# The feed-forward layer of a two-block model: both weights in one interleaved stream, the output summed in four PSUM banks

## The chip, the cores and the metric

The kernel runs on all 8 cores of one Trainium2 chip. The cores do not exchange data: each computes the whole first block for all 256 tokens and then its own 32 tokens of the second block. The metric is the device time in microseconds (us) of the slowest core. Engines are named as the profile names them: PE (TensorE matmul), PEld (its weight loads), ACT (ScalarE), DVE (VectorE), POOL (GpSimd) and SP (SyncE, here the engine that issues the weight transfers). A granted clock of 1.00 in the profile is TensorE at 2.4 GHz, 0.50 is 1.2 GHz.

## The reference

The model is a first block (attention, gated mixing and a feed-forward layer with square-relu) and a second one (state-space and convolution mixing, then an expert layer with gathered rows). The change touches only the feed-forward layer of the first block and what stands around it:

```
h = rmsnorm(x, norm_pre_ffn[l])
f = jnp.square(jax.nn.relu(h @ w_ff1[l])) @ w_ff2[l]
x = x + rmsnorm(f, norm_post_ffn[l])
```

Here `x` is 256 tokens x 1024, `w_ff1` is 1024 x 4096, `w_ff2` is 4096 x 1024, all float32. The norm after the layer needs the sum of squares over all 1024 outputs of a token, so nothing behind it can start before the last output of `f` is there.

## The kernel before, in words

**Units.** Everything is held transposed: features on the 128 partitions, the 256 tokens along the free dimension. All weights of the first block arrive as a stream of 105 units of 128 x 1024 floats (512 KB): `STREAM`, line 68. Unit numbers are fixed, `U_F1` = 29 to 60 for the first weight of the feed-forward layer, `U_F2` = 61 to 92 for the second, `U_XB` = 93 to 104 for the input weight of the second block. SP loads a unit into one of four `raw` slots (`load`, line 352), ACT makes its high half in fp32r (`hi_to`, line 967, the copy is line 973) and DVE the low half (`lo_to`, line 1338, line 1344), both in one of three slots of `W`. ACT may make the high half of unit u only when PE has finished unit u-3 (the semaphore `unit`), and SP may load unit u only when the low half of u-4 is made. The engines run their programs in the order written out by hand; there is no scheduler.

**A unit on PE** is 24 matmuls of 128 x 128 weights on 256 columns: 8 tiles, each as high x high, high x low, low x high (`three`, lines 427 to 431). A unit of the first weight makes one tile of 128 hidden features from all 8 tiles of `h` (`h_unit`, line 440). Two units make a group, which fills one PSUM bank (`f1_bank`, line 343).

**The first weight** (lines 681 to 690) goes through 16 groups. DVE applies relu and the norm's scale to a group (`f_relu`, line 1533, instruction line 1538) into one of three `FT` buffers, ACT squares it (line 1159) and copies it into `F1H` (line 1161), DVE subtracts to get `F1L` (`f_low`, line 1530). In DVE's program `f_low` of group g-1 stands right behind `f_relu` of group g, and `f_relu` of g stands behind the conversion of both units that PE uses two units later. `F1H` and `F1L` hold all 32 hidden tiles (2 x 32 KB of each partition).

**The second weight** (lines 691 to 703) is laid out by output tile: output tile j takes the four units 61+4j to 64+4j and goes over all 32 hidden tiles into half a bank (`f2_bank`, line 344). Two tiles are a pair. When a pair is done, ACT squares it and writes it times the norm's gain to `Y` (lines 1182 to 1186) and DVE adds the squares (`sum_pair`, lines 1557 and 1558), while PE goes on with the next pair. So only the fourth pair's square, its addition and then the column sum on PE (`tile_sum`, line 704) stand behind the last matmul.

**Behind it** come, one after the other: the root on ACT (line 1187), the reciprocal on DVE (line 1562), the addition to `X` in five steps (`add_normed`, line 1507), the high parts `XH` on ACT (`raw_high`, line 1189) and low parts `XL` on DVE (`raw_low`, line 1565, instruction line 1385), and the first two units of the next weight on PE (`first_pair`, line 711). Dummy matmuls (`keep_warm`, line 422) run between the column sum and `first_pair`.

**Early tiles.** The second block's weights go through a ring. Its first nine places are `DEEP`. Eight of them are free during the feed-forward layer and are loaded by SP at every second unit from unit 42 on (line 396); the ninth lies over `F1L` and is loaded only when the layer is done (lines 404 and 405, issued at line 379).

Of the kernel before, what the change touches and what calls it, by code (L numbers as in the profile page):

```python
# [67 lines left out]
STREAM = [("w_in", 17), ("w_kv", 4), ("w_out", 8), ("w_ff1", 32), ("w_ff2", 32), ("w_xb", 12)]  # L68
U_QK, U_FV, U_GU, U_MQ, U_KM, U_VM, U_WO, U_F1, U_F2, U_XB, NU = 0, 6, 12, 15, 17, 19, 21, 29, 61, 93, 105
NRAW, NSLOT = 4, 3  # L70

# [9 lines left out]
NEARLY = 8  # L81
# [41 lines left out]
def build(nc, io, out_d):  # L123
    ctx = ExitStack()
    with ctx:
# [75 lines left out]
        F1H, F1L = (tensor(P1b, n, [128, 32, 256], F32R) for n in ("F1H", "F1L"))  # L201
# [141 lines left out]
        f1_bank = lambda g: (6 + g) % 8  # L343
        f2_bank = lambda j: (6 + j) % 8
# [6 lines left out]
        def sync_program(e):  # L351
# [6 lines left out]
            def load_own(u):  # L358


                if u < NEARLY:
                    e.wait_ge(s["unit"], U_F1)
                elif u < NDEEP:
                    e.wait_ge(s["unit"], U_XB)
# [18 lines left out]
            for u in range(NU):  # L383
# [34 lines left out]
        def tensor_program(e):  # L418
# [262 lines left out]
            for m in range(32):  # L681
                g = m // 2
                if g >= 8 and m % 2 == 0:
                    e.wait_ge(s["f_relu"], g - 7)
                if m == 0:
                    first_pair(U_F1, [ps[f1_bank(0)][:, half(n)] for n in range(2)], 2, XH, XL)
                elif m > 1:
                    h_unit(U_F1 + m, ps[f1_bank(g)][:, half(m)], C256)
                if m == 2:
                    tile_sum(5, SQ1, 4)  # L690
            for j in range(8):
                b = f2_bank(j // 2)
                if j % 2 == 0:
                    e.wait_ge(s["f_relu"], 9 + j // 2)
                for q in range(4):
                    u = U_F2 + 4 * j + q
                    weights(u)
                    for k in range(8):
                        if j == 0 and k % 2 == 0:
                            e.wait_ge(s["f_lo"], (q * 8 + k) // 2 + 1)  # L700
                        t = three(ps[b][:, half(j)], slot(u, slice(k * 128, k * 128 + 128)),
                                  (F1H[:, q * 8 + k, :], F1L[:, q * 8 + k, :]), q == 0 and k == 0, q == 3 and k == 7)
                    t.then_inc(s["unit"], 1)
            tile_sum(4, SQ1, 5, 2)
# [251 lines left out]
        def scalar_program(e):  # L956
# [200 lines left out]
            def f_square(g):  # L1157
# [3 lines left out]
                e.activation(flat(F1H[:, 2 * g:2 * g + 2, :]), FT[:, g % 3, :], ACT.Copy).then_inc(s["f_hi"], 1)  # L1161
# [5 lines left out]
            for m in range(32):  # L1167
                hi_to(U_F1 + m + 3)
                if m == 3:
                    root(N_PFF, 5, 256, 1.0 / 1024, eps6)  # L1170
                if m % 2 and m > 1:
                    f_square(m // 2 - 1)
            f_square(15)
            for j in range(8):
                if j == 2:

                    e.wait_ge(s["ws"], 2)
                    e.wait_ge(s["unit"], U_F2)
                    e.activation(XH[:, :, 0:N_META], METAS[:, :, :], ACT.Copy).then_inc(s["meta_h"], 1)
                for q in range(4):  # L1180
                    hi_to(U_F2 + 4 * j + q + 3)
                if j % 2:
                    p = ps[f2_bank(j // 2)]
# [151 lines left out]
        def vector_program(e):  # L1335
# [208 lines left out]
            for m in range(32):  # L1544
# [3 lines left out]
                if m == 3:  # L1548
                    inverse(N_PFF, 256)
# [601 lines left out]
```

## Time and profile before

| | us |
|---|---|
| median of 3 runs (lowest, highest) | 627.43 (624.51, 628.96) |
| the profiled execution, its own time | 619.94 |
| its span on the slowest core (core 0) | 618.1 |
| spans of the 8 cores | 608.8 to 618.1 |
| PE busy on core 0, share of the span | 85% |
| DVE, ACT, POOL busy | 57%, 42%, 18% |

The profile is of one execution, 7.5 us below the median of the timed runs and 1.8 us longer than its own span; costs below come from its rows and are differences, so they are added to either. Times in the rows are us from the start of the span on core 0. In a timeline row the first number is the start, the second the time from the first start to the last end of the merged instructions, `xN` how many they are, and the bracket how long the engine stood idle before and what released it. Matmuls overlap in the rows (each is shown with 0.28 us, but one starts every 0.12 us), so the distance between starts is the rate. The feed-forward layer lies between 163.67 (first matmul) and 348.89 (last matmul's end).

### The profile page before, as it was taken

What the parts mean: (1) busy time and instruction counts of PE and PEld (TensorE: products, weight loads), DVE (VectorE), ACT (ScalarE), POOL (GpSimd) and SP (SyncE); (2) the same over time, 40 slices, a digit from 0 to 9 for tenths busy, and PEclk for the clock granted to TensorE, in tenths of its full rate; (3) what the DMA queues carried; (4) which work ended last, traced back from release to release, by engine and by line L of the source; (5) the groups of instructions that cost most, each with busy time, mean ns of one, the idle gap of its engine ahead of it and who ended that gap; (6) DMA issues with size and microseconds to landing.
All of it is one profiled execution on the core that took longest, in us unless ns stands there. A gap on an engine that the chain in (4) does not pass through costs nothing.

```text
span 618.1 us, 9194 instructions; the slowest of 8 cores (608.8 to 618.1 us)
## 1 busy us (share of the span) xinstructions
PE 530.6 (86%) x3699; PEld 420.8 (68%) x3699; DVE 352.7 (57%) x626; ACT 260.8 (42%) x435; POOL 111.1 (18%) x111
## 2 busy tenths in 40 slices
PE   7999999999899999999999798999999914445545
PEld 3899877786699999999999498956893312000000
DVE  3976665553976666644545798415933435935333
ACT  5649654455656555644443563424520203020003
POOL 0100000000000000000000123156400067677600
PEclk9997999999999999999999998998768855565568
DMA  8764322233168885676556354699648769999991
GB/s 272 261 204 139 103 69 68 73 132 104 34 188 290 247 295 186 183 212 184 194 171 204 99 174 137 179 333 340 238 125 261 270 182 325 328 334 327 328 317 41
DMA packets 35468, 125.97 MB, mean 204 GB/s; under 512 B 4226, under 2 KB 5122, under 8 KB 35298
## 3 DMA queue, kind: packets, MB, share of 16 engines
q1 hardware_dynamic: 25778, 91.14, 46.1%
q0 software_dynamic: 9216, 33.56, 16.7%
q8 instruction: 29, 0.48, 0.3%
q10 hardware_dynamic: 432, 0.69, 0.3%
q14 instruction: 13, 0.11, 0.1%
HBM read 125.24 MB, written 0.13 MB: 203 GB/s over the span
## 4 chain that ended last, share of the span: by engine, by line
PE 61%; DVE 12%; issue 11%; DMA 9%; POOL 3%; ACT 2%; DVEq 0%; SPq 0%; POOLq 0%; ACTq 0%
PE ps L429 13%; PE ps L431 13%; PE ps L430 13%; DMA spare<-in_w_up,plain 4%; DMA DEEP<-in_w_up,plain 3%; PE ps L819 2%; PE ps L617 2%; PE ps L738 2%; DVE plain L1588 1%; DMA raw<-in_w_in 1%; PE ps L472 1%; DVE W L1344 1%; PE ps L829 1%; DMA DEEP<-in_w_down,plain 1%; POOL DEEP L2004 1%
## 5 line engine op out<-in xcount | busy, mean ns | idle before, releaser
L1344 DVE TENSOR_TENSOR W<-raw,W 128x1024 fp32r<-128x1024 f32 x101 | 122.8, 1223 | 94.1 <-ACT W L973 94.1
L973 ACT ACTIVATE W<-raw 128x1024 fp32r<-128x1024 f32 x105 | 110.1, 1055 | 80.3 <-PE ps L431 63.6
L429 PE MATMUL ps<-XH,W 128*128 128x256 f32 (+1 forms) x360 | 104.2, 289 | 2.5 <-DVE W L1344 2.4
L430 PE MATMUL ps<-XL,W 128*128 128x256 f32 (+1 forms) x360 | 103.5, 287 | 0.0
L431 PE MATMUL ps<-XH,W 128*128 128x256 f32 (+1 forms) x360 | 102.8, 286 | 0.0
L429 PEld LDWEIGHTS ps<-XH,W 128*128 128x128 f32 x360 | 69.2, 192 | 3.5 <-issue 2.6
L429 PE MATMUL ps<-F1H,W 128*128 128x256 f32 x256 | 71.5, 279 | 0.0
L430 PE MATMUL ps<-F1L,W 128*128 128x256 f32 x256 | 71.5, 279 | 0.0
L431 PE MATMUL ps<-F1H,W 128*128 128x256 f32 x256 | 71.5, 279 | 0.0
L431 PEld LDWEIGHTS ps<-XH,W 128*128 128x128 f32 x360 | 69.6, 193 | 0.0
L430 PEld LDWEIGHTS ps<-XL,W 128*128 128x128 f32 x360 | 69.4, 193 | 0.0
L1923 POOL MEMSET plain<- 128x36 f32 x1 | 0.1, 137 | 327.8 <-DVE X L1518 327.8
L430 PEld LDWEIGHTS ps<-F1L,W 128*128 128x128 f32 x256 | 48.1, 188 | 0.0
L431 PEld LDWEIGHTS ps<-F1H,W 128*128 128x128 f32 x256 | 48.1, 188 | 0.0
L429 PEld LDWEIGHTS ps<-F1H,W 128*128 128x128 f32 x256 | 48.1, 188 | 0.0
L944 PE MATMUL ps<-spare,plain 128*32 128x512 f32 x68 | 24.8, 947 | 23.5 <-DMA spare<-in_w_up,plain 15.5
L944 PE MATMUL ps<-DEEP,plain 128*32 128x512 f32 x60 | 23.2, 1041 | 25.0 <-DMA DEEP<-in_w_up,plain 17.7
L1319 ACT ACTIVATE plain<-plain,small 128x2 f32<-128x2 f32 x16 | 4.6, 295 | 77.4 <-DVE raw L1840 43.7
L944 PEld LDWEIGHTS ps<-DEEP,plain 128*32 128x32 f32 x60 | 3.1, 139 | 45.5 <-issue 29.4
L944 PEld LDWEIGHTS ps<-spare,plain 128*32 128x32 f32 x68 | 3.3, 132 | 42.6 <-issue 32.2
L1840 DVE SCALAR_TENSOR_TENSOR DEEP<-DEEP,late 128x1024 f32<-128x1024 f32 x16 | 19.0, 1222 | 23.4 <-DMA DEEP<-in_w_down,plain 23.4
L1840 DVE SCALAR_TENSOR_TENSOR raw<-raw,late 128x1024 f32<-128x1024 f32 x16 | 19.0, 1222 | 21.3 <-DMA raw<-in_w_down,plain 21.3
(319 smaller groups left out, 1102.2 us busy)
## 6 DMA issues: line engine op xcount, KB each, us to landing
raw<-in_w_ff SPq DMA_DIRECT2D x64, 512.0 KB, 4.2
DEEP<-in_w_own SPq DMA_DIRECT2D x32, 512.0 KB, 9.8
spare<-in_w_own SPq DMA_DIRECT2D x18, 512.0 KB, 12.3
raw<-in_w_in SPq DMA_DIRECT2D x17, 512.0 KB, 6.9
raw<-in_w_xb SPq DMA_DIRECT2D x12, 512.0 KB, 4.3
raw<-in_w_own SPq DMA_DIRECT2D x12, 512.0 KB, 7.8
raw<-in_w_out SPq DMA_DIRECT2D x8, 512.0 KB, 3.5
raw<-in_w_kv SPq DMA_DIRECT2D x4, 512.0 KB, 3.6
```

Source lines behind the costliest of these rows:

```text
L429: e.matmul(out, wh, xh, start=first, stop=False, skip_group_check=shared)
L430: e.matmul(out, wh, xl, start=False, stop=False, skip_group_check=shared)
L431: return e.matmul(out, wl, xh, start=False, stop=last, skip_group_check=shared)
L472: e.matmul(outs[n], wh, xh[:, k, 0:n_cols], start=first, stop=False, skip_group_check=True)
L617: t = e.matmul(ps[o][lo:lo + 64, i * 128:i * 128 + 128], src[:, q, h * 64:h * 64 + 64], PT[:, n % 4, q * 128:q * 128 + 128], start=q == 0, ...
L738: t = e.matmul(out if x.shape[2] == WIDE else wide(out), ring(u)[:, k * 128:k * 128 + 128], moving, start=k == 0, stop=k == 7)
L819: t = e.matmul(ps[banks[half_]][at:at + m, :], x, ring(own_number(u))[:, 512 * half_:512 * half_ + 512], start=c < places, stop=c >= n - p ...
L829: t = e.matmul(out if src is GFOLD else wide(out), src[:, 128 * m:128 * m + 128], sum_parts, start=True, stop=True)
L944: t = e.matmul(ps[(3, 5)[half_]][at:at + OWN, :], A[:, i % (2 * BATCH), :], ring(up_slot(i))[:, 512 * half_:512 * half_ + 512], start=i < ...
L973: e.activation(parts_at(u)[0], source(u), ACT.Copy).then_inc(s["hi"], 1)
L1344: e.tensor_tensor(low_, source(u), high_, ALU.subtract).then_inc(s["lo"], 1)
L1840: e.scalar_tensor_tensor(ring(down_slot(i)), ring(down_slot(i)), 1.0, XREP, ALU.mult, ALU.mult, accum_out=HS[:, i:i + 1]).then_inc(s["u_do ...
```

## The change

The two weights become one stream of 64 units in the order of the table `FFN`: groups 0, 1, 2 of the first weight ("up"), then in turn the second weight's rows for group g-3 ("down") and the first weight's group g, and at the end the rows for groups 13, 14 and 15. A down unit holds the 128 rows of one hidden tile for all 8 output tiles (`w_ff2` as it lies in memory). PE adds each unit into all 8 output tiles, which stay in banks 0 to 3 from the first group to the last; up groups go through banks 6, 7, 4, 5. `F1H` and `F1L` keep 6 tiles in place of 32. The last group (`ffn_last`) goes by output tile with both of its units, and signals pairs 0, 1, 2 as they are done; units 91 and 92 are signalled at its last output tile. Squares, gains and additions of all four pairs now stand behind the loop. `DEEP`'s nine places are all loaded during the layer, one at every third unit, and SP no longer loads the ninth behind it. Unit numbers 29 to 92 and everything outside the layer stay. In the diff the first loop over `FFN` behind `ffn_last` is ACT's, the second DVE's.

```
+STREAM = [("w_in", 17), ("w_kv", 4), ("w_out", 8), ("w_ff", 64), ("w_xb", 12)]
+FFN = [("up", 0), ("up", 1), ("up", 2)]
+for _g in range(3, GROUPS_FF):
+    FFN += [("down", _g - 3), ("up", _g)]
+FFN += [("down", GROUPS_FF - 3), ("down", GROUPS_FF - 2), ("down", GROUPS_FF - 1)]
...
-                if u >= U_F1 + 12 and n_own < NEARLY and u % 2 == 0:
+                if u >= U_F + 12 and n_own < NDEEP and u % 3 == 0:
                     load_own(n_own)
...
-                    for n_own in range(NEARLY, NDEEP):
-                        load_own(n_own)
...
+            def ffn_part(g, n, j, first, last):
+                return three(ps[j // 2][:, half(j)], slot(AT_FF["down", g] + n, slice(j * 128, j * 128 + 128)),
+                             (F1H[:, 2 * (g % 3) + n, :], F1L[:, 2 * (g % 3) + n, :]), first, last, True)
+            def ffn_down(g):
+                if g == 0:
+                    e.wait_ge(s["yg"], 4)
+                e.wait_ge(s["f_lo"], g + 1)
+                for n in range(2):
+                    weights(AT_FF["down", g] + n)
+                    for j in range(8):
+                        t = ffn_part(g, n, j, g == 0 and n == 0 and j % 2 == 0, False)
                     t.then_inc(s["unit"], 1)
+            def ffn_last(g):
+                e.wait_ge(s["f_lo"], g + 1)
+                weights(AT_FF["down", g])
+                weights(AT_FF["down", g] + 1)
+                for j in range(8):
+                    for n in range(2):
+                        t = ffn_part(g, n, j, False, n == 1)
+                        if j == 7:
+                            t.then_inc(s["unit"], 1)
+                    if j in (1, 3, 5):
+                        t.then_inc(s["wo"], 1)
...
+            for b, (kind, g) in enumerate(FFN):
+                hi_to(U_F + 2 * b + 3)
...
+                hi_to(U_F + 2 * b + 4)
...
+                if b and FFN[b - 1][0] == "up":
+                    f_square(FFN[b - 1][1])
+            for j in range(4):
+                if j < 3:
+                    e.wait_ge(s["wo"], 4 + j)
+                else:
+                    e.wait_ge(s["unit"], U_XB)
+                square(SQ1[:, 2 * j:2 * j + 2, 0:256], pair(ps[j][:, :]))
+                if j < 2:
+                    weighted(j, j, "post_ffn")
+            weighted(2, 2, "post_ffn")
+            weighted(3, 3, "post_ffn")
...
+            for b, (kind, g) in enumerate(FFN):
+                lo_to(U_F + 2 * b + 3)
...
+                if (kind, g) == ("down", GROUPS_FF - 2):
+                    f_low(GROUPS_FF - 1)
+                lo_to(U_F + 2 * b + 4)
...
+                if b and FFN[b - 1][0] == "up":
+                    f_relu(FFN[b - 1][1])
+            for i in range(1, 4):
+                sum_pair(4, i, SQ1, SQ_FF)
```

Three places of the order are shown. Line numbers of the changed program are higher by some 30 on ACT and DVE and by 4 on PE: `three` is lines 433 to 435, `hi_to`'s copy line 1000, `lo_to`'s line 1376.

PE, behind the third group (units 33 and 34 into bank 4), in the changed program:

```order
L433 MATMUL ps4<-XH,W 128x256
L434 MATMUL ps4<-XL,W 128x256
L435 MATMUL ps4<-XH,W 128x256
L433 MATMUL ps0<-F1H,W 128x256
L434 MATMUL ps0<-F1L,W 128x256
L435 MATMUL ps0<-F1H,W 128x256
L433 MATMUL ps0<-F1H,W 128x256
L434 MATMUL ps0<-F1L,W 128x256
L435 MATMUL ps0<-F1H,W 128x256
L433 MATMUL ps1<-F1H,W 128x256
```

The matmuls that read hidden tiles of group 0 stand here at once; before, units 35 and 36 of the first weight stood here and the first matmul on `F1H` came 26 units later.

ACT, from the last hidden group to the root of the norm, before:

```order
L973 ACTIVATE W<-raw 128x1024 x8
L980 ACTIVATE plain1<-ps0 128x2x256
L1142 ACTIVATE plain1<-ps0,vec 128x256 x2
L973 ACTIVATE W<-raw 128x1024 x8
L980 ACTIVATE plain1<-ps1 128x2x256
L1142 ACTIVATE plain1<-ps1,vec 128x256 x2
L987 ACTIVATE RSI<-ps4,cst 128x256
```

and in the changed program:

```order
L1000 ACTIVATE W<-raw 128x1024 x3
L1007 ACTIVATE plain1<-ps0 128x2x256
L1169 ACTIVATE plain1<-ps0,vec 128x256 x2
L1007 ACTIVATE plain1<-ps1 128x2x256
L1169 ACTIVATE plain1<-ps1,vec 128x256 x2
L1007 ACTIVATE plain1<-ps2 128x2x256
L1007 ACTIVATE plain1<-ps3 128x2x256
L1169 ACTIVATE plain1<-ps2,vec 128x256 x2
L1169 ACTIVATE plain1<-ps3,vec 128x256 x2
L1014 ACTIVATE RSI<-ps4,cst 128x256
```

Before, eight conversions of weights stood ahead of each pair's square; now all four squares stand in one row, behind the conversion of units 92, 93 and 94.

DVE at the same place, in the changed program:

```order
L1562 TENSOR_TENSOR F1L<-plain1,F1H 128x512
L1376 TENSOR_TENSOR W<-raw,W 128x1024 x3
L1410 TENSOR_TENSOR plain1<-plain1 128x2x256 x3
L1591 TENSOR_TENSOR XL<-METAS,XH 128x8x16
L1381 RECIPROCAL RSI<-RSI 128x256
```

The three additions of squares stand together; before, two of them stood between conversions (behind 18 and 8 of them) and one at the end.

## Rows read from the trace of the kernel before

**Rows 1.** Windows: busy us (count) of PE, PEld, DVE, ACT, POOL, PEclk, DMA, GB/s.

```profile
175.00:260.00 85.00, 85.00 (x716) 84.95 (x715) 56.28 (x62) 47.57 (x59) 0.00 (x0) 1.00 0.73 237
260.00:348.90 88.90, 88.87 (x762) 88.67 (x760) 42.36 (x38) 39.39 (x46) 0.00 (x0) 1.00 0.62 189
350.28:357.80 7.52, 5.90 (x17) 2.08 (x18) 5.96 (x11) 2.27 (x5) 0.00 (x0) 1.00 0.14 51
152.00:163.67 11.67, 10.71 (x57) 5.72 (x56) 7.33 (x11) 8.80 (x19) 0.00 (x0) 1.00 0.16 52
13.00:19.90 6.90, 6.12 (x28) 6.12 (x29) 6.15 (x10) 5.04 (x9) 0.00 (x0) 0.51 0.97 309
381.70:385.10 3.40, 3.40 (x17) 3.40 (x16) 2.90 (x6) 0.12 (x1) 0.00 (x0) 0.50 0.71 275
400.00:440.00 40.00, 40.00 (x272) 28.25 (x271) 17.53 (x41) 16.16 (x29) 21.87 (x24) 1.00 1.01 332
```

**Rows 2.** Chain of waits, end of the layer: start us, us, engine, tile, line.

```profile
348.76 0.13 PE ps L431
...
349.54 0.70 DVE plain L1378
350.28 1.15 PE ps L437 x4
...
358.79 4.97 DVE XL L1385 x8
```

**Rows 3.** Timeline of DVE, third group and a later one.

```profile
183.22 2.36 DVE L1344 TENSOR_TENSOR W<-raw,W 128x1024 fp32r<-128x1024 f32 x2 [2.31 <-ACT W L973]
185.50 0.68 DVE L1538 SCALAR_TENSOR_TENSOR plain<-ps,RSI 128x512 f32<-128x512 f32 x1
186.10 0.68 DVE L1530 TENSOR_TENSOR F1L<-plain,F1H 128x512 fp32r<-128x512 f32 x1
...
253.65 0.68 DVE L1530 TENSOR_TENSOR F1L<-plain,F1H 128x512 fp32r<-128x512 f32 x1
```

**Rows 4.** Timeline of PE where the fourth group begins.

```profile
184.93 0.28 PE L429 MATMUL ps<-XH,W 128*128 128x256 f32 x1
```

**Rows 5.** Timeline of ACT, second conversions of two groups and of later units.

```profile
250.81 1.06 ACT L973 ACTIVATE W<-raw 128x1024 fp32r<-128x1024 f32 x1 [0.51 <-PE ps L431]
...
256.52 1.06 ACT L973 ACTIVATE W<-raw 128x1024 fp32r<-128x1024 f32 x1 [0.51 <-PE ps L431]
...
340.57 1.06 ACT L973 ACTIVATE W<-raw 128x1024 fp32r<-128x1024 f32 x1 [1.74 <-PE ps L431]
...
346.17 1.06 ACT L973 ACTIVATE W<-raw 128x1024 fp32r<-128x1024 f32 x1 [1.74 <-PE ps L431]
```

**Rows 6.** Timelines of ACT and DVE behind the attention's output weight.

```profile
154.93 2.04 ACT L980 ACTIVATE plain<-ps 128x512 f32<-128x512 f32 x4
156.83 1.59 ACT L1142 ACTIVATE plain<-ps,vec 128x256 f32<-128x256 f32 x4
...
156.02 2.29 DVE L1378 TENSOR_TENSOR plain<-plain 128x512 f32<-128x512 f32 x3 [1.26 <-ACT plain L980]
```

**Rows 7.** Timeline of PE, matmuls that end a wait.

```profile
13.78 0.58 PE L472 MATMUL ps<-MXH,W 128*128 128x256 f32 x1 [4.94 <-DVE W L1344]
...
380.26 0.36 PE L429 MATMUL ps<-XH,W 128*128 128x272 f32 x1 [2.38 <-DVE W L1344]
```

**Rows 8.** Timeline of PE: units of one half bank, then of eight half banks.

```profile
30.18 0.28 PE L429 MATMUL ps<-MXH,W 128*128 128x256 f32 x1
...
32.56 0.28 PE L431 MATMUL ps<-MXH,W 128*128 128x256 f32 x1
...
153.59 0.28 PE L429 MATMUL ps<-MXH,W 128*128 128x256 f32 x1
...
155.97 0.28 PE L431 MATMUL ps<-MXH,W 128*128 128x256 f32 x1
```

**Rows 9.** Timeline of SP: the ninth early tile.

```profile
359.19 0.43 SPq L379 DMA_DIRECT2D DEEP<-in_w_own  x1
```

More of the change, by code:

```diff
@@ L200, in build @@
         P1b = stack()
-        F1H, F1L = (tensor(P1b, n, [128, 32, 256], F32R) for n in ("F1H", "F1L"))
+        F1H, F1L = (tensor(P1b, n, [128, 6, 256], F32R) for n in ("F1H", "F1L"))
         P1b.close()
@@ L678, in tensor_program, with ffn_up @@
             keep_warm(5, WARM_FFN, 256)
[L681 to L702, printed above, removed]
-                    t.then_inc(s["unit"], 1)
+            def ffn_up(g):
+                if g >= 4:
+                    e.wait_ge(s["f_relu"], g - 3)
+                if g == 3:
+                    e.wait_ge(s["rs"], N_PFF)
+                outs = [ps[up_bank(g)][:, half(n)] for n in range(2)]
+                if g == 0:
+                    first_pair(AT_FF["up", 0], outs, 2, XH, XL)
+                    return
+                for n in range(2):
+                    h_unit(AT_FF["up", g] + n, outs[n], C256)
+                    if g == 1 and n == 0:
+                        tile_sum(5, SQ1, 4)
@@ L704, in tensor_program @@
+            ffn_last(GROUPS_FF - 1)
             tile_sum(4, SQ1, 5, 2)
@@ L1160, in f_square @@
                 e.wait_ge(s["f_sq"], g + 1)
-                e.activation(flat(F1H[:, 2 * g:2 * g + 2, :]), FT[:, g % 3, :], ACT.Copy).then_inc(s["f_hi"], 1)
+                if g >= 3:
+                    e.wait_ge(s["unit"], AT_FF["down", g - 3] + 2)
+                e.activation(flat(F1H[:, 2 * (g % 3):2 * (g % 3) + 2, :]), FT[:, g % 3, :], ACT.Copy).then_inc(s["f_hi"], 1)
             e.wait_ge(s["unit"], U_MQ + 2)
@@ L1166, in scalar_program @@
                 square(SQ1[:, c:c + 2, 0:256], X[:, c:c + 2, :])
[L1167 to L1186 removed]
+            for b, (kind, g) in enumerate(FFN):
+                hi_to(U_F + 2 * b + 3)
+                if (kind, g) == ("down", GROUPS_FF - 2):
+                    e.wait_ge(s["ws"], 2)
+                    e.wait_ge(s["unit"], AT_FF["up", GROUPS_FF - 1] + 2)
+                    e.activation(XH[:, :, 0:N_META], METAS[:, :, :], ACT.Copy).then_inc(s["meta_h"], 1)
+                hi_to(U_F + 2 * b + 4)
+                if b == 1:
+                    root(N_PFF, 5, 256, 1.0 / 1024, eps6)
+                if b and FFN[b - 1][0] == "up":
[10 more added lines that the diff above has]
+            weighted(3, 3, "post_ffn")
             root(N_FF, 4, 256, 1.0 / 1024, eps6)
@@ L1542, in f_relu @@
                     f_low(g - 1)
-            for m in range(32):
-                lo_to(U_F1 + m + 3)
-                if m == 0:
+            for b, (kind, g) in enumerate(FFN):
+                lo_to(U_F + 2 * b + 3)
+                if b == 0:
                     sum_tiles(3, SQ1, SQ_PFF)
-                if m == 3:
+                if (kind, g) == ("down", GROUPS_FF - 2):
+                    f_low(GROUPS_FF - 1)
+                lo_to(U_F + 2 * b + 4)
+                if b == 1:
                     inverse(N_PFF, 256)
-                if m % 2 and m > 1:
-                    f_relu(m // 2 - 1)
-            f_relu(15)
-            f_low(15)
-            for m in range(32):
-                lo_to(U_F2 + m + 3)
-                if m in (17, 25):
-                    sum_pair(4, m // 8 - 1, SQ1, SQ_FF)
-            sum_pair(4, 3, SQ1, SQ_FF)
+                if b and FFN[b - 1][0] == "up":
+                    f_relu(FFN[b - 1][1])
+            for i in range(1, 4):
+                sum_pair(4, i, SQ1, SQ_FF)
             e.wait_ge(s["meta_h"], 1)
@@ L2125 @@
     cst, cstb, masks = _constants()
+    ff = {"up": _units(a["w_ff1"][0]), "down": a["w_ff2"][0].reshape(32, 128, 1024)}
     shared = {
```

33 lines of the change are left out of this document (16 added, 17 removed).

## The prediction

> **What bounds the kernel now.** I read the windows first. From 175 to 348.9 PE is busy for 85.00 of 85.00 us and 88.87 of 88.90 us at a granted clock of 1.00 [rows 1]. So the feed-forward layer (64 units) is bounded by PE alone: ACT and DVE are busy for about half of it, the transfers use 0.73 and 0.62 of the DMA engines, and the passage from the first weight to the second costs nothing. There is no idle time in it that another order could win back. The chain of waits comes next, because behind the last matmul (348.76 + 0.13 = 348.89) it leaves PE: a square on ACT, an addition on DVE, the column sum on PE from 350.28, later the low parts on DVE until 363.76 [rows 2]. This passage is latency, one piece after another, and whatever is put into it comes out at the end. The timelines then give prices: how late the hidden tiles of a group are complete [rows 3 to 5], and what four squares in a row take [rows 6].
>
> **The change part by part.**
>
> *The matmuls.* Their number stays: 64 x 24. An up unit takes (256.52 - 250.81)/2 = 2.855 us, a down unit (346.17 - 340.57)/2 = 2.80 us [rows 5], or 0.119 and 0.117 us per matmul. The new down units go over eight half banks with one moving tile; their nearest rows are the attention's output units, which do the same at 2.38/20 = 0.119 us. But the same tensors `MXH` and `MXL` gave 2.38/20 = 0.119 us in units that stay in one half bank too [rows 8], so the small difference follows the tensor and not the banks. I take 0; the upper bound is 768 x 0.002 = 1.5 us, the lower one nothing.
>
> *The conversions* keep their number and order, two per 5.7 us on each engine; relu, square, copy and subtraction come half as often. Cover: PE's 2.8 us per unit against 1.06 + 1.22 us for a unit's two halves. Nothing gained, nothing lost.
>
> *A new wait at the first down group.* PE now needs `F1L` of group 0 directly behind the third group. DVE's program up to there is as before: two conversions from 183.22, relu of group 1, and only then `f_low(0)`, from 186.10 to 186.78 [rows 3]. PE has issued the third group when the fourth begins, at 184.93 [rows 4]. So PE stands until 186.82 (0.04 for the signal): **+1.9 us**. Queued behind it on PE is the whole layer, and the conversions wait for PE's units, so none of this is caught up.
>
> *A new wait at the end.* For the other groups there are two blocks between `f_relu` and the matmuls. At the end two down groups follow each other: `f_low(14)` stands behind `f_relu(15)`, which stands behind the conversion that starts in the middle of down group 13. In the steady rows this conversion starts at 250.81, and the next `f_low` ends at 253.65 + 0.68 = 254.33 [rows 3, 5]: 3.52 us. PE goes on to that group's second unit at 184.93 + 11.5 x 5.71 = 250.60 [rows 4, 5], so the conversion starts 0.21 us behind that point (a matmul signals at its end, 0.28 us behind its start). PE then gets group 14 at 0.21 + 3.52 + 0.04 = 3.77 us and would have wanted it at 2.80: **+1.0 us**. `f_low(15)` no longer stands behind a relu and is in time.
>
> *The passage behind the layer.* Before, three pairs were squared and added under PE's work; the rest took 350.28 - 348.89 = 1.39 us to the column sum. Now T, the end of the last matmul, goes like this. ACT first has to convert unit 94, which waits for unit 91, and that is signalled three matmuls before T: start T - 0.33, end T + 0.73. Squares take 2.04/4 = 0.51 us and gains 1.59/4 = 0.40 us [rows 6]. With the written order (square, two gains, square, two gains, square, square) the third square ends at 0.73 + 0.51 + 0.80 + 0.51 + 0.80 + 0.60 = T + 3.95, the fourth at about T + 4.5. DVE needs 0.70 us for each addition [rows 2] and a signal between: second one to T + 4.69, third from 4.73 to T + 5.4, where the column sum starts. **+4.0 us**. The last four gains end by T + 6 under the column sum. The early signals of pairs 0 to 2 help nothing, as ACT stands at unit 94 while they arrive.
>
> *The clock there.* PE stands 5.4 us in place of 1.4. Both long stands in the trace, 4.94 and 2.38 us [rows 7], are followed by a stretch at half clock [rows 1], with 6.12/28 = 0.22 us per matmul. The column sum then takes 1.15 x 0.22/0.119 = 2.1 us: **+1.0 us** (bounds 0 and 1.0). Slow dummy matmuls and slow first matmuls of the next weight behind it I cost at nothing: the chain of waits runs there through DVE, whose low parts end last, at 363.76, 12.3 us behind the column sum [rows 2]; if PE came later than that, the bound is the 1.6 us of rival 2.
>
> *The early tile.* One transfer of 512 KB leaves the queue at 359.19 [rows 9]. From 400 to 440 the DMA engines are full at 332 GB/s, yet PE is busy for 40.00 of these 40 us [rows 1], so tiles are not what PE waits for. I take 0; the bound is 0.52 MB / 332 GB/s = -1.6 us.
>
> The profiled execution, 619.94 us, lies 7.5 us below the median of the runs; the difference is added to both. **Sum**: 1.9 + 1.0 + 4.0 + 1.0 = +7.9 us. Behind the layer every stage hangs on it, so it passes to the end: 619.94 + 7.9 = 627.8 us for the profiled execution, 627.43 + 7.9 = **635 us** for the median.
>
> **A rule against the change.** The rows of the attention's output units, which go through the four banks in turn, show 0.119 us per matmul at a granted clock of 1.00 [rows 1, 8]. The Trainium skill, page "TensorE: Matmul & The Clock Gate", section "A second HAM failure mode: psum-queue depth-cycling", tells of a kernel that goes through PSUM's banks in each iteration, in which PE's short pauses between groups make the clock fall and rise again and again. By that rule the trace so far does not agree; it is a rival below with its own price.
>
> **The rivals.**
> 1. *The forecast*, 633.5 to 636: 52%.
> 2. *The first wait brings the clock down too.* A stand of 2.38 us was followed by 3.4 us at half clock, one of 1.41 us was not (348.89 to 350.28, clock 1.00 up to 357.80) [rows 1, 2, 7]; 1.9 lies between. 3.4 us at 0.22 in place of 0.119 lose 3.4 x (1 - 0.119/0.22) = 1.6 us: 636.6. 22%.
> 3. *The squares do run under the last group.* Pairs 0 to 2 are complete 36, 24 and 12 matmuls before T (4.2, 2.8 and 1.4 us). If ACT were past the conversion of unit 94 by then, only the fourth square and addition would stay behind T, the passage would keep its 1.39 us, and the sum would be 2.9: 630.3, no slower than a measurement can tell. The point that decides is whether ACT gets unit 91's signal some 4 us before T. For it: the signals exist. Against it: the order of ACT and of `ffn_last`. With an earlier `f_low` in the two waits it would be 627. 10%.
> 4. *The two waits are hidden and only the passage grows*, if DVE reaches `f_low` sooner than in the rows: 632.4. 8%.
> 5. *The early tile and a fuller queue pay*: 7.9 - 1.6 = +6.3 us, 633.7. 6%.
> 6. *The clock swings with the banks.* Half clock in all 32 down units would cost 32 x 24 x (0.22 - 0.117) = 79 us, in a quarter of them 20: 655. 2%.
>
> **How the numbers follow.** The predicted time is case 1. Within 1% is about what a measurement of this kernel can tell from no change, here 6.3 us: 633.7. Slower by more: most of case 1, all of 2 and 6, a part of 5, together 0.64. Within: case 3, 4, the lower end of 1 and half of 5, 0.32. Faster by over 1% needs a gain that no row offers: 0.04. The range is 630 (case 3) to 638 (case 2 with the 1.5 us of the matmuls); the forecast's own is 633 to 637.
>
> **What would show it.** In the trace after: PE idle for about 1.9 us ahead of the first matmul that reads `F1H`, released by DVE's `F1L`; about 1.0 us idle some 14 us before the layer's end; 5.4 us between the last matmul and the column sum, with a conversion and four squares on ACT in it; down units of 2.80 us; granted clock 1.00 through the layer but for these places. The forecast is wrong if the column sum starts less than 4 us behind the last matmul, if either wait is missing, or if the time behind the column sum (268 us to the span's end) shrinks by more than 2 us, since then a later stage took the delay up.

## The result, and the profile after

The median is 629.13 us (12 executions, 625.28 to 672.06); the kernel before, run in turn with it, has 628.13 (12, 615.72 to 669.95). The ratio is 1.0193 with a 95% interval of 1.0126 to 1.0261; unlike the medians, it leaves out executions in which cores ran at a lower clock and the time was longer. So two statements stand side by side: the median of all moved by 1.0 us, and by the ratio the kernel became 1.3 to 2.6% slower. The forecast was 635.0 (630 to 638): the median lies below the range. Why both are true is the subject of what follows.

The profiled execution took 625.28 us. The first line of its page and the list of the cores (span, mean granted clock):

```profile
PE 531.1 (85%) x3699; PEld 419.3 (67%) x3699; DVE 352.4 (57%) x626; ACT 261.0 (42%) x435; POOL 110.9 (18%) x111
...
core 0: 621.0 us, clock 0.889
core 1: 622.6 us, clock 0.886
core 2: 623.5 us, clock 0.874
core 3: 620.9 us, clock 0.872
core 4: 623.0 us, clock 0.885
core 5: 616.0 us, clock 0.895
core 6: 617.4 us, clock 0.899
core 7: 616.6 us, clock 0.895
```

The shares of the engines are those of before. Each of the eight cores is slower: 616.0 to 623.5 here, 608.8 to 618.1 before. Rows below are of core 2 where no core is named.

**The first wait.** The timelines of PE and DVE at the first down group (they answer to [rows 3, 4]):

```profile
180.60 0.28 PE L435 MATMUL ps<-XH,W 128*128 128x256 f32 x1
182.68 0.40 PE L433 MATMUL ps<-F1H,W 128*128 128x256 f32 x1 [1.80 <-issue]
182.88 0.41 PE L434 MATMUL ps<-F1L,W 128*128 128x256 f32 x1
...
179.02 2.36 DVE L1376 TENSOR_TENSOR W<-raw,W 128x1024 fp32r<-128x1024 f32 x2 [2.31 <-ACT W L1000]
181.30 0.68 DVE L1570 SCALAR_TENSOR_TENSOR plain<-ps,RSI 128x512 f32<-128x512 f32 x1
181.90 0.68 DVE L1562 TENSOR_TENSOR F1L<-plain,F1H 128x512 fp32r<-128x512 f32 x1
```

Between the two starts on PE lie 2.08 us, where a matmul follows every 0.12: 1.96 us lost, 1.9 forecast. The bracket says "issue", but DVE's rows name the reason: `F1L` ends at 182.58, the matmul starts 0.10 later. The matmuls behind it start 0.21 us apart, and windows show for how long:

```profile
182.90:186.30 3.40, 3.40 (x18) 3.40 (x18) 1.23 (x1) 1.35 (x2) 0.00 (x0) 0.51 0.49 190
186.30:260.00 73.70, 73.70 (x628) 73.70 (x627) 39.03 (x39) 35.23 (x40) 0.00 (x0) 1.00 0.77 238
260.00:335.00 75.00, 75.00 (x639) 75.00 (x638) 40.28 (x39) 35.52 (x40) 0.00 (x0) 1.00 0.66 195
```

3.4 us at half clock (PEclk, third number from the end), then 1.00, as in [rows 1]. Core 6 has the same stand and no such stretch:

```profile
183.38 0.35 PE L433 MATMUL ps<-F1H,W 128*128 128x256 f32 x1 [1.76 <-issue]
...
183.50:187.00 3.50, 3.50 (x31) 3.50 (x32) 1.23 (x1) 1.91 (x3) 0.00 (x0) 1.00 0.53 183
```

**The second wait** (PE, then DVE):

```profile
336.76 0.28 PE L435 MATMUL ps<-F1H,W 128*128 128x256 f32 x1
337.91 0.38 PE L433 MATMUL ps<-F1H,W 128*128 128x256 f32 x1 [0.87 <-DVE F1L L1562]
...
337.18 0.68 DVE L1562 TENSOR_TENSOR F1L<-plain,F1H 128x512 fp32r<-128x512 f32 x1
```

1.15 - 0.12 = 1.03 us lost, 1.0 forecast, and no clock stretch behind it on any core.

**The passage behind the layer** (ACT, DVE, PE; it answers to [rows 2, 6]):

```profile
349.14 1.06 ACT L1000 ACTIVATE W<-raw 128x1024 fp32r<-128x1024 f32 x1 [4.19 <-PE ps L435]
350.10 0.58 ACT L1007 ACTIVATE plain<-ps 128x512 f32<-128x512 f32 x1
350.58 0.83 ACT L1169 ACTIVATE plain<-ps,vec 128x256 f32<-128x256 f32 x2
351.29 0.60 ACT L1007 ACTIVATE plain<-ps 128x512 f32<-128x512 f32 x1
351.77 0.86 ACT L1169 ACTIVATE plain<-ps,vec 128x256 f32<-128x256 f32 x2
352.48 1.12 ACT L1007 ACTIVATE plain<-ps 128x512 f32<-128x512 f32 x2
...
353.14 1.49 DVE L1410 TENSOR_TENSOR plain<-plain 128x512 f32<-128x512 f32 x2 [0.52 <-ACT plain L1007]
...
354.69 2.07 PE L441 MATMUL ps<-plain,cst 128*128 128x256 f32 x4 [5.30 <-DVE plain L1410]
...
353.50:360.30 6.80, 5.62 (x9) 1.76 (x10) 4.19 (x8) 2.11 (x7) 0.00 (x0) 0.50 0.09 36
```

ACT is held 4.19 us at the conversion of unit 94, then come the squares with gains between them, DVE's additions, and PE has stood for 5.30 us (5.4 forecast, 1.39 before). The column sum takes 2.07 us, at a granted clock of 0.50 (the last line is a window), in place of 1.15. Every term of the forecast's sum is in the trace at its forecast size.

### The profile page after: what moved, and what is told of

It is laid out like the page before. It is cut to its first block, busy times and chain, and to the rows that moved or that the text cites. A ratio compares the mean times of both kernels' runs of the same rounds, so it can differ in the third digit from the quotient of the medians.

```text
span 623.5 us, 9221 instructions; the slowest of 8 cores (616.0 to 623.5 us)
## 1 busy us (share of the span) xinstructions
PE 531.1 (85%) x3699; PEld 419.3 (67%) x3699; DVE 352.4 (57%) x626; ACT 261.0 (42%) x435; POOL 110.9 (18%) x111
## 4 chain that ended last, share of the span: by engine, by line
PE 58%; DVE 13%; issue 12%; DMA 8%; POOL 5%; ACT 3%; POOLq 0%; DVEq 0%; SPq 0%; ACTq 0%
PE ps L433 13%; PE ps L434 12%; PE ps L435 12%; DMA spare<-in_w_up,plain 5%; PE ps L846 2%; DVE W L1376 2%; PE ps L621 2%; POOL raw L2025 2%; PE ps L765 2%; DVE plain L1618 1%; DMA raw<-in_w_in 1%; POOL DEEP L2034 1%; PE ps L856 1%; PE ps L607 1%; DMA DEEP<-in_w_down,plain 1%
## 5 line engine op out<-in xcount | busy, mean ns | idle before, releaser
L433 PE MATMUL ps<-F1H,W 128*128 128x256 f32 x256 | 72.4, 283 | 2.7 <-issue 1.8
L435 PE MATMUL ps<-F1H,W 128*128 128x256 f32 x256 | 72.1, 282 | 0.0
L433 PEld LDWEIGHTS ps<-XH,W 128*128 128x128 f32 x360 | 68.3, 190 | 3.1 <-issue 2.6
L435 PEld LDWEIGHTS ps<-XH,W 128*128 128x128 f32 x360 | 68.8, 191 | 0.0
L433 PEld LDWEIGHTS ps<-F1H,W 128*128 128x128 f32 x256 | 48.8, 191 | 3.1 <-issue 2.0
L435 PEld LDWEIGHTS ps<-F1H,W 128*128 128x128 f32 x256 | 48.9, 191 | 0.0
L433 PE MATMUL ps<-MXH,W 128*128 128x256 f32 x96 | 28.7, 299 | 1.2 <-DVE W L1376 1.1
```

Source lines behind the costliest of these rows:

```text
L433: e.matmul(out, wh, xh, start=first, stop=False, skip_group_check=shared)
L435: return e.matmul(out, wl, xh, start=False, stop=last, skip_group_check=shared)
```

## The experiments

**Does the delay arrive at the end?** First the two kernels again, without an edit.

> The kernel before, once more, as the base of the comparison on the same chip. Theory A (what the layer and the passage behind it lose arrives at the end in full): the mean span of the eight cores is about 6 us shorter than that of the changed kernel. Theory B (a later stage takes part of the loss up): 0 to 4 us shorter.

> The changed kernel, once more. Both theories: layer 189.6 us from its first to its last matmul (185.0 before), 5.3 us to the column sum (1.4 before). Theory A: the mean core span is 6 to 8 us above that of the kernel before, the time of the slowest core 1.0 to 1.3% longer. Theory B: 0 to 4 us and under 0.7%.

Before: median 626.25, ratio 1.011 (0.992 to 1.030) to the kernel before in the same series of runs (a "call" in the expectations), that is to itself, so this is how far a median wanders. After: 627.92, 1.0135 (1.0026 to 1.0245). A median thus cannot separate the theories, and the mean span of all cores, which both theories named, doesn't either: it is 3.3 us apart, on the side of theory B, with a disturbed pair of cores in all seven executions of before and in three of after. Stages can. From the traces I take the time of each stage on every core, and the mean over the cores that are not in a *low pair*. In the timed executions I mean by that two neighbouring cores (0 and 1, 2 and 3, ...) with a mean granted clock of 0.87 or less; in the traces, two that were below full clock for over 180 us. The cuts are mine, and they differ: cores 4 and 5 of the profile of before, at 0.875 and 0.872, are a low pair by the second and not by the first. What happens there this profile shows, windows of core 4, then of core 0 (its two lines from 421.90 and 422.00 on), and last one of core 6 of the second profile of before:

```profile
403.00:421.90 18.90, 18.90 (x112) 9.44 (x110) 3.66 (x13) 7.23 (x13) 12.13 (x17) 1.00 1.00 334
421.90:459.00 37.10, 35.93 (x258) 31.71 (x255) 25.64 (x40) 12.98 (x23) 13.79 (x11) 0.70 0.67 226
422.00:442.70 20.70, 20.42 (x132) 16.59 (x128) 17.32 (x27) 8.99 (x16) 12.58 (x11) 0.81 1.01 343
...
421.90:459.00 37.10, 34.04 (x276) 26.71 (x273) 27.01 (x41) 17.04 (x28) 19.25 (x15) 0.91 0.76 265
422.00:442.70 20.70, 20.16 (x137) 13.45 (x133) 14.27 (x24) 9.93 (x17) 14.70 (x13) 1.00 1.00 343
...
359.50:416.00 56.50, 56.50 (x378) 49.56 (x376) 30.83 (x62) 21.11 (x32) 17.36 (x15) 0.81 0.71 222
```

In the stage in which PE was busy for 40.00 of 40 us [rows 1], below the dense stage, the clock of cores 4 and 5 falls at 421.9 and 421.7. It doesn't fall to 0.50 but to a third level, 0.81, between the two; behind it come stretches at 0.50, which core 0 has too, and 0.81 again until 496 to 497, later for short stretches only. This level is what marks a low pair in the traces: 13 pairs of the 18 profiles have it, for 64 to 139 us, and no other core has it at all. From the end of the next weight to the last step ahead of the first gathered rows the four low cores in two profiles of before take 101.8 us on average, the twelve others 91.9.

Means in us, cores outside low pairs (two profiles of before, four of after, one to three of the others), counted from the last matmul of the layer in columns 3 to 6:

| kernel | layer | to the column sum | to the next weight's first matmul on `XL` | to the end of that weight | to the end |
|---|---|---|---|---|---|
| before | 185.0 | 1.4 | 14.1 | 52.9 | 266.8 |
| after | 189.2 | 5.3 | 18.9 | 56.7 | 271.0 |
| early subtraction | 185.3 | 5.3 | 18.8 | 56.9 | 269.7 |
| short passage | 189.1 | 1.4 | 13.9 | 53.1 | 266.9 |
| both mends | 185.4 | 1.4 | 14.0 | 53.1 | 266.1 |
| before, with pause | 185.1 | 5.2 | 19.2 | 57.3 | 270.7 |
| before, with dummies | 184.9 | 7.8 | 20.4 | 59.1 | 271.7 |

All timed executions, with the cut of 0.87 (the 12 of before that stand with the result are told without their cores and are not among them):

| kernel | executions, with a low pair | median of all | median without a low pair | mean of cores outside low pairs |
|---|---|---|---|---|
| before | 77, 58 | 627.0 | 619.2 | 611.2 |
| after | 31, 13 | 628.8 | 627.8 | 619.5 |
| early subtraction | 12, 4 | 624.5 | 623.6 | 615.9 |
| short passage | 12, 5 | 625.8 | 623.9 | 616.4 |
| both mends | 27, 18 | 627.2 | 619.2 | 611.8 |
| before, with pause | 24, 10 | 625.4 | 623.6 | 616.1 |
| before, with dummies | 16, 7 | 628.1 | 626.4 | 618.4 |
| ninth tile late | 6, 1 | 628.6 | 628.0 | 620.5 |

This cut is too low. Of the 13 pairs that are at 0.81 in a profile, three have a mean clock of 0.87 or less and 12 one of 0.88 or less; every other pair of the profiles lies above 0.88. With a cut of 0.88 the kernel before has a low pair in 62 of 77 executions, the changed kernel in 22 of 31 and the one with both mends in 23 of 27. What the cores outside lose stays: 610.9 for the kernel before, 618.9 for the changed one and 611.1 with both mends. How much rarer low pairs are in the changed kernel does not stay, and below the counts are given with both cuts where something hangs on them.

**Early subtraction.** DVE's `f_low` of group g-1 goes ahead of the conversions and of `f_relu` of group g:

```
                                        ALU.max, ALU.mult).then_inc(s["f_relu"], 1)
-                if g:
-                    f_low(g - 1)
 
             for b, (kind, g) in enumerate(FFN):
+                if b > 1 and FFN[b - 1][0] == "up":
+                    f_low(FFN[b - 1][1] - 1)
                 lo_to(U_F + 2 * b + 3)
```

> Only DVE's order is changed: the low part of group g-1 is taken at the head of the block behind up group g, ahead of the conversions. If the two stands of PE come from that order, both (1.96 and 1.03 us) fall under 0.2 us, the half-clock stretch behind the first one goes, and the layer takes 185.0 to 185.4 us; the passage stays at 5.3 us. Theory A: 4.6 us off the mean core span of the changed kernel. Theory B: 0 to 3 us off. Rival on the clock: if the stretch at half clock does not come from the stand, the layer takes about 186.7 us.

Median 624.51, ratio 1.0042 (0.9988 to 1.0097). The layer falls to 185.3: both waits and the clock stretch are gone; DVE's row there has no longer a relu and two conversions ahead of it:

```profile
179.70 0.70 DVE L1562 TENSOR_TENSOR F1L<-plain,F1H 128x512 fp32r<-128x512 f32 x1 [1.36 <-ACT F1H L1190]
180.65 2.36 DVE L1376 TENSOR_TENSOR W<-raw,W 128x1024 fp32r<-128x1024 f32 x2 [0.26 <-ACT W L1000]
```

Cores outside low pairs win 3.6 us (619.5 to 615.9); the mean span of all cores, which the theories named, falls by 2.9, inside theory B's 0 to 3 and short of theory A's 4.6.

**Both mends.** The same, and the conversion of unit 94 behind the squares on ACT and behind the additions on DVE, so that squares of pairs 0 to 2 run as they are signalled:

```
-                hi_to(U_F + 2 * b + 4)
+                hi_to(min(U_F + 2 * b + 4, U_XB + 1))
...
-                if j < 2:
+                if j < 3:
                     weighted(j, j, "post_ffn")
-            weighted(2, 2, "post_ffn")
+            hi_to(U_XB + 2)
             weighted(3, 3, "post_ffn")
...
-                lo_to(U_F + 2 * b + 4)
+                lo_to(min(U_F + 2 * b + 4, U_XB + 1))
...
                 sum_pair(4, i, SQ1, SQ_FF)
+            lo_to(U_XB + 2)
```

> The order of the first experiment, and in addition the conversion of unit 94 moved behind the four squares on ACT and behind the additions on DVE, with the gains of pair 2 between squares. If ACT standing at unit 94 is what makes the passage long, it falls from 5.3 to 1.4 us; if the squares and gains by themselves are too long to run under the last group, it stays above 3 us. Layer 185.0 to 185.4 us. Theory A: the time of the kernel before within 0.3%, 8 us off the changed kernel's mean core span. Theory B: less than 5 us off.

> The changed kernel with the early subtraction and the short passage, once more. Cores outside low pairs at 611 to 612, within 1 us of the kernel before. Share of low pairs: if the stand behind the layer decides it, as high as that of the kernel before; if the interleaved layer makes them rarer, as low as that of the changed kernel. Median of the slowest core: within 1% of the kernel before either way.

> The changed kernel with both mends (passage of 1.4 us, no waits), third time; so far 13 of 20 executions with a low pair. Theory A (the passage counts): as many as in the kernel before. If the interleaved layer counts: as few as in the changed kernel. Cores outside low pairs at 612.

Medians 627.39, 622.98 and 628.12; ratios 1.0026 (0.9939 to 1.0112) and 1.0015 (0.9884 to 1.0146), none for the last. The mean span of all cores is 5.8 us below that of the changed kernel in the first of them, between the two theories. ACT, then PE, in the second of them:

```profile
345.02 0.60 ACT L1007 ACTIVATE plain<-ps 128x512 f32<-128x512 f32 x1
345.51 0.84 ACT L1169 ACTIVATE plain<-ps,vec 128x256 f32<-128x256 f32 x2
346.42 0.60 ACT L1007 ACTIVATE plain<-ps 128x512 f32<-128x512 f32 x1
346.91 1.05 ACT L1000 ACTIVATE W<-raw 128x1024 fp32r<-128x1024 f32 x1
...
347.80 1.13 PE L441 MATMUL ps<-plain,cst 128*128 128x256 f32 x4 [1.41 <-DVE plain L1410]
```

The passage is back at 1.41 us, the cores at 611.8 against 611.2: what the change cost is in these two places, and without them the new layer is worth what the old one was. That is also rival 3's mechanism, shown by the kernel that takes away what stood against it.

**Short passage alone**, the second mend without the first.

> The changed kernel, with the passage behind the layer shortened alone: ACT and DVE convert unit 94 behind the four squares and additions, the gains of pair 2 stand between the squares. The two waits stay. Layer by the trace as in the changed kernel (188 to 190 us), last matmul to column sum 1.4 us as before. What is disputed is the slowest core's time. By a low pair I mean two neighbouring cores whose mean granted clock is 0.87 or less; so far 62 of 176 pairs were low in the kernels with a passage of 1.4 us (before and the one with both mends), 17 of 124 in those with 5.3 us. Theory A (the short passage brings the low pairs, the rest of the change has nothing to do with it): low pairs in over a quarter, cores outside them at about 610.5 + 4 = 614.5 us, median of the slowest core 628 to 631. Theory B (the interleaved layer brings fewer low pairs, whatever the passage): under 15% low, median 622 to 625.

625.79, ratio 1.0058 (1.0012 to 1.0104). Layer 189.1, passage 1.4, cores at 616.4, some 2 above what theory A named. 10 of 48 pairs are low (19 of 92 in the kernel before in the same series): between the numbers of the two theories. The median lies between them too.

**A pause in the kernel before**: six squares, each behind the one before, ahead of the layer's last square.

```
+                    if j == 7:
+                        for i in range(6):
+                            if i:
+                                e.wait_ge(s["f_sq"], 16 + i)
+                            e.activation(SQ1[:, j - 1:j + 1, 0:256], pair(p[:, :]), ACT.Square).then_inc(s["f_sq"], 1)
+                        e.wait_ge(s["f_sq"], 22)
                     square(SQ1[:, j - 1:j + 1, 0:256], pair(p[:, :]))
```

> The kernel before with six more squares, one behind the other, ahead of the last square of the layer: ACT works, PE stands idle about 4 us longer ahead of the column sum, nothing else changes. Both theories: last matmul to column sum 5 to 6 us, cores outside low pairs at about 615 us (610.5 + 4 and 0.5 for the clock). Theory A (the stand of PE makes low pairs rarer): low in under 20% of the pairs, median of the slowest core 621 to 625, not above the kernel before. Theory B (the passage has nothing to do with the low pairs): over 30% low as before, median 630 to 633.

> The kernel before with six more squares ahead of the last square of the layer, once more. If a longer stand of PE behind the layer makes low pairs rarer: low pairs in under two thirds of the share that the kernel before has in the same call. If the share changes from call to call and not with the stand: the same share as the kernel before within a few pairs. Either way cores outside low pairs at about 616, 5 us above the kernel before.

> The kernel before with six more squares ahead of the last one (PE stands 5.2 us in place of 1.4 ahead of the column sum), third time. So far 6 of its 18 executions had a low pair, against 22 of 34 of the kernel before in the same calls. Theory A (a later column sum makes low pairs rarer): at most half the share of the kernel before in this call. Theory B (chance of the calls): the same share, and over all calls the difference shrinks. Cores outside low pairs at 616 either way.

Ratios 1.0089 (1.0043 to 1.0135), 1.0059 (0.9974 to 1.0144), 1.0139 (1.0039 to 1.024). PE's row is the changed kernel's own, without its layer:

```profile
354.17 2.08 PE L437 MATMUL ps<-plain,cst 128*128 128x256 f32 x4 [5.19 <-DVE plain L1384]
```

The cores outside low pairs lose 4.9 us (611.2 to 616.1) for 3.8 us of stand and 0.95 of half clock: the passage comes out at the end in full. Yet the medians of all executions are 626.85, 623.81 and 625.92, beside 624.34, 627.40 and 627.05 of the kernel before in the same series. Of the pairs 14 of 96 are low, on the side of theory A (22 of 96 with the cut of 0.88, where the kernel before has 113 of 308), though two of three medians lie above its 621 to 625. One known delay, seen in full on the undisturbed cores, and in no direction in the median: this is the changed kernel's case in small.

**Dummies in the kernel before**, PE busy and not standing:

```
+            keep_warm(5, 9)
             tile_sum(4, SQ1, 5, 2)
```

> The kernel before with nine more dummy matmuls of 512 columns on PE between the last matmul and the column sum: the same place, about 6.5 us more (some 8 us in all), but PE busy throughout. Theory A (it is the stand of PE and not the delay that makes low pairs rarer): over 30% of the pairs low, cores outside at about 617, median of the slowest core 632 to 635. If the delay alone counts: under 20% low and a median of 624 to 627. If delays behind the layer are taken up by a later stage: cores outside low pairs under 614.

> The kernel before with the column sum 6.4 us later and PE busy with dummy matmuls until then, once more. If the stand of PE counts: low pairs in as many executions as in the kernel before (so far 4 of 8 here). If the delay counts: as few as with the pause. Cores outside low pairs at 619.

629.59, ratio 1.0141 (0.9995 to 1.0288), and 626.81, 1.0182 (1.0092 to 1.0272). The column sum starts 7.8 us behind the layer and takes its old 1.13 us:

```profile
345.61 7.92 PE L422 MATMUL ps<-small 128*1 128x512 f32 x18
353.46 1.13 PE L437 MATMUL ps<-plain,cst 128*128 128x256 f32 x4
```

So it is the stand that brings the half clock there, not the lateness. Cores outside low pairs: 618.4, 7.2 us for 6.4. Only 8 of 64 pairs are low (18 of 64 with the cut of 0.88), against theory A in the form that PE must stand.

**Filling the first wait** of the changed kernel with dummies.

```
+                    e.wait_ge(s["rs"], N_PFF)
+                    keep_warm(5, 4, 256)
```

> The changed kernel with four dummy matmuls of 256 columns ahead of the first down group, so that PE works through part of the first wait and stands 1.4 to 1.6 us there in place of 1.96. If the length of the stand brings the half-clock stretch: no core has one in the layer, the layer is 187.5 to 188 us on all cores. If something else does (the change of tensors, the banks): still in 5 or more of the 8 cores, layer 189.5 us.

```profile
182.44 1.90 PE L426 MATMUL ps<-small 128*1 128x256 f32 x8
184.27 0.39 PE L433 MATMUL ps<-F1H,W 128*128 128x256 f32 x1
184.50 0.28 PE L434 MATMUL ps<-F1L,W 128*128 128x256 f32 x1
```

627.98 in two executions. The four dummies, which are eight rows on each core, filled the wait wholly, more than I had meant. No core has the stretch (0 of 8; 19 of 32 in four profiles of the changed kernel), the layer is 188.1 us: the stand brings the stretch, not the change to `F1H` or to the banks. Why it comes on some cores and not on others, with a stand that is the same within 0.04 us, stays open.

**The ninth early tile late**, as before the change:

```
-                if u >= U_F + 12 and n_own < NDEEP and u % 3 == 0:
+                if u >= U_F + 12 and n_own < NDEEP - 1 and u % 3 == 0:
...
+                    load_own(NDEEP - 1)
```

> The changed kernel with the ninth early tile loaded behind the layer, as before the change. If the early tile is worth nothing (the forecast): layer, passage and the stages behind it as in the changed kernel, cores outside low pairs at 619 to 620. If it pays its transfer: first gather and end 1 to 1.6 us later than in the changed kernel, cores outside low pairs at 621.

628.59, ratio 1.0108 (0.9942 to 1.0275). Cores outside low pairs at 620.5, with a standard error of 0.8: between the two numbers. A worth of the tile of up to 1.6 us is neither shown nor excluded.

**Are low pairs rarer?** The changed kernel beside the others:

> The changed kernel again, beside the kernel before on the same chip. Theory A (what the change adds reaches the end in full on every core that is not in a low pair, a pair of neighbours with a mean granted clock of 0.87 or less; the slowest core's median moves less because low pairs set it in most runs of the kernel before): cores outside low pairs at 619 to 620 against 611 for the kernel before, +8 to +9 us; in executions without a low pair the slowest core at 627 to 628 against 619 to 620. The gap of the two medians then hangs on the share of low pairs alone: some +8 where few executions of the kernel before have one, +1 to +2 where most have. Theory B (a later stage takes the delay up): cores outside low pairs less than 4 us apart.

> The changed kernel, fourth time; so far 10 of 25 executions with a low pair, the slowest core at 627.7 without one and 632.4 with one. Theory A: at most half the share of the kernel before in this call. Theory B: the same share, and then a median some 3 to 5 us above the kernel before. Cores outside low pairs at 619 to 620.

626.78, ratio 1.0089 (0.9967 to 1.0211), and 629.68, 1.0206 (1.0119 to 1.0292). Over all executions the cores outside low pairs are 8.3 us apart (611.2 and 619.5), as theory A of the first of these two expectations has it. Executions with a low pair by the cut of 0.87, series by series: in the first, before 18 of 23 (and 7 of 7), both mends 10 of 14, against after 3 of 7, early subtraction 4 of 12; in the second, before 13 of 23, short passage 5 of 12, against pause 5 of 12, dummies 4 of 8, filled wait 0 of 2; in the third, before 9 of 11, both mends 3 of 6, against after 2, pause 1, ninth tile 1, each of 6; in the fourth, before 11 of 13, both mends 5 of 7, against after 3 of 6, pause 4 of 6, dummies 3 of 8. Together: 81 of 116 with a column sum 1.4 us behind the layer, 35 of 91 with a later one (here with the 12 of the result, 5 with a low pair). Of the expectations on shares, "under two thirds" came out for the pause in the third series (1 of 6 against 9 of 11), "at most half" did not in the fourth, for the pause (4 of 6) or the changed kernel (3 of 6 against 11 of 13). By this cut the later column sum goes with rarer low pairs in every series, barely in the second; the interleaved layer doesn't decide it (both mends: 18 of 27), and neither does PE's standing (dummies: 7 of 16).

With the cut of 0.88 most of that is gone: 92 of 116 against 63 of 91, and 17 of 20 on both sides in the fourth series. In the profiles 4 of 24 pairs are at 0.81 with the early column sum and 9 of 48 with the later one. So that low pairs are rarer is not shown. What does differ is how low they are: of the pairs at 0.88 or less, 123 of 161 lie at 0.865 or less with the early column sum and 29 of 95 with the later one. One profile shows what a deep pair can be. Cores 6 and 7 of the second profile of before go to 0.81 at 359.4 and 359.2 us, 16 us behind the layer (the last window above), and lose 12.1 us in the dense stage; the other 12 pairs go there 25 to 28 us behind the end of the next weight, and cores 4 and 5 of the first profile lose 7.9. Whether an early fall is what makes the deep pairs of the timed executions, and by what a later column sum would put it off, no run shows; that stays open.

## Why the prediction was wrong

*Right, by its own steps.* First wait 1.96 for 1.9; second 1.03 for 1.0; passage 5.30 for 5.4, held at unit 94's conversion as written; column sum 2.07 for 2.1. On the 13 of 32 profiled cores without a clock stretch the layer grew from 185.0 to 188.0: +3.0 for 2.9. Down units run at 0.117 us per matmul, as before, so the banks cost nothing.

*The rule.* The windows show a granted clock of 1.00 from 186.30 to 335 with the down units going through four banks. The Trainium skill's page "TensorE: Matmul & The Clock Gate", section "A second HAM failure mode: psum-queue depth-cycling", tells of a clock that swings where PE goes through the banks and pauses shortly between groups. Here PE goes through them without such pauses (it is busy for 73.70 of 73.70 us from 186.30 on), the clock does not swing, and rival 6 is out.

*Rival 2 is in part true.* The first wait was followed by half clock on 19 of 32 cores, which took 190.2 - 188.0 = 2.2 us (1.6 forecast). Over all cores that is +1.3.

*What was given back.* Before, 3.4 us of half clock followed a stand in the next weight (the 381.70 line of [rows 1]); 10 of 16 cores had it within 21 to 45 us of the layer's end, of the changed kernel 0 of 32. So +4.9 at that weight's first matmul on `XL` is +3.8 at its end; "passes to the end" was 1 us too much there. From there on nothing is taken up: +4.2 at the end. Layer and rest are +8.4, and timed cores outside low pairs 619.5 - 611.2 = +8.3 (each mean has a standard error of 0.23). The forecast's +7.9 is there, in part by luck: the layer cost 1.3 more than forecast, the passage and the column sum 0.8 less at the end than their 5.0. (The rivals' chances add up to 1.00 and leave nothing for the 0.04 given to a faster kernel; nothing below hangs on that.)

*The step that failed* is "the difference is added to both". I took 619.94 + 7.9 for the profiled execution and 627.43 + 7.9 for the median, though I had seen that the first lay 7.5 us below the second, and did not ask what these 7.5 us were. They are low pairs: 58 of 77 executions of the kernel before have one at 0.87 or less, in 57 of them it holds the slowest core, and their median is 628.4, that of the others 619.2. (The profiled execution has a pair at 0.81 too, but that pair's slower core ends level with core 0, which is in none: 618.1 us both.) A delay on all cores adds to the second number: 619.2 + 7.9 = 627.1, measured 627.8. It doesn't simply add to the first. In the changed kernel only 13 of 31 executions have a pair so low, and these have a median of 632.1, +3.7 and not +8.4. With the cut of 0.88 it is the same: 618.9 to 626.7 without a low pair, 628.1 to 631.0 with one. In the profiles the six low cores of the changed kernel take 97.9 us for the dense stage against 92.8 on the others, a loss of 5.1 where before it was 10.0. So the median went from one that deep low pairs set, 628, to one that milder pairs and undisturbed cores set together, 629. That is shown for the bookkeeping. The reason why the pairs became milder is not, and the two losses rest on six and four cores.

Of the conditions named, the layer's and the passage's came out as written, and the time behind the column sum went from 265.4 to 265.7, so no later stage took the delay up. The one missing was on the spread of cores. A better working would have read the list of cores of before (clock 0.872 and 0.875 on cores 4 and 5), the 0.81 in their windows and the 7.5 us as a second way to the end, and have given it a chance of its own, with a median between 628 and 635.

No version is faster than the kernel before: without a low pair the slowest core is at 619.2 with both mends and at 619.2 before.

## What to carry to other kernels

Before adding a difference to a median, find out which cores make that median: if the profile lies well off it, another mechanism may set the slowest core in the other executions, as here, and a delay on all cores then adds to the profile's time but not surely to the median. Before counting disturbed executions by a cut on a mean, look in the profiles for what marks them: by a cut at 0.87 the changed kernel seemed to have about half as many, by one at 0.88, which follows the 0.81 of the traces, nearly as many. Judge a change of under 2% by stages and by each core's span, where 8 us can be told from 4, and not by the slowest core alone. When a product is moved to just behind the making of its operands, look at what the maker's engine has queued ahead of the last operand: here both waits and the passage came from conversions in front of short work, and reordering them gave all of it back.

## What was not expected of the hardware

- Two neighbouring cores fall together to a granted clock of 0.81, a level beside 1.00 and 0.50 that no core outside such pairs shows: at 421.9 and 421.7 us in one profile of before, at 431.9 and 431.7 in that of after, in 12 of 13 pairs 25 to 28 us behind the end of the next weight. The pair falls behind the others in the dense stage (0.70 against 0.91 in the windows above, and 5 to 12 us).
- A stand of 1.96 us of PE was followed by 3.4 us at half clock on 19 of 32 cores, one of 1.03 us on none, one of 5.3 us on all 32.
- A stand costs again behind itself: 3.8 us of pause ahead of the column sum cost 4.9 us at the end, since the column sum then ran at half clock; the same place with PE kept busy did not slow it.
